# Interleaving the middle's 48 background modulation rows with earlier stages

### What is the reference?

```python
def first_block(x, c, ctx, c_ctx, ada_w, ada_b, ...):
    for l in range(DEPTH):                        # DEPTH = 2
        last = l == DEPTH - 1
        m_lat = jnp.split((silu(c) @ ada_w[l] + ada_b[l])[:, None, :], 6, axis=-1)   # 6 x 1024 columns
        m_ctx = jnp.split(silu(c_ctx) @ ada_w[l] + ada_b[l], 6, axis=-1)
        h = modulate(rmsnorm(x, norm_mix[l]), m_lat[0], m_lat[1])
        hc = modulate(rmsnorm(ctx, norm_mix[l]), m_ctx[0], m_ctx[1])
        ...                                       # projections, rotation, attention, Fourier and pooling branches
        x = x + m_lat[2] * merge(yf, yp, ya, gates, w_out[l])
        h2 = modulate(rmsnorm(x, norm_ffn[l]), m_lat[3], m_lat[4])
        x = x + m_lat[5] * peer(h2, peer_wq[l], peer_keys[l], peer_u[l], peer_v[l])
        ...                                       # the same for ctx when not last
    return x

def reference(...):
    return second_block(first_block(...), mem_2, ...)
```

### What was edited?

Four stages that hosted no rows or few get a pace at which they host many, and the paces of attention, merge and output become shorter, so that the 48 rows are assigned earlier. Nothing is added to or taken from the work.

```diff
         host[0] = sums
-        for stage, pace in zip(mix_late(1), (None, 2.6, None, None, 4.8, 2.0)):
+        for stage, pace in zip(mix_late(1), (1.6, 1.6, 1.6, 1.6, 3.0, 1.5)):
             sums.host(stage, pace)
         turn, out_, norm, back, keys = to_keys(1, 0)
         sums.host(turn)
-        sums.host(out_, 1.8)
+        sums.host(out_, 1.2)
         sums.host(lambda: rest_of_second(sums, 24, 40, 4), None, 32)
         sums.host(norm)
         sums.host(back)
```

### What did one profiled run look like?

One profiled execution on the slowest core, in us unless ns is written; L12 is line 12 of the kernel. 1 busy time (PEld: TensorE's weight loads), 2 busy tenths in 40 slices (PEclk: granted clock), 3 DMA queues, 4 the chain that ended last, 5 costly groups with the idle time before them and its releaser, 6 DMA issues. The chain is left out here.

```text
span 3669.0 us, 30847 instructions
## 1 busy us (share of the span) xinstructions
PE 2754.8 (75%) x8477; PEld 1394.8 (38%) x8477; DVE 2518.5 (69%) x5595; ACT 812.4 (22%) x2047; POOL 1683.0 (46%) x1722
## 2 busy tenths in 40 slices
PE   7998857687788766773187986188608899999998
PEld 3555733123372232221022573032202265576555
DVE  3664878888797687989955458887896536423542
ACT  2242300222123200320032421023003203410341
POOL 2332655675447665776774335667677400000000
PEclk9988878896999888996599898689859999999999
DMA  7543699998999999998999359999999853234322
GB/s 273 173 154 127 216 363 404 387 396 318 370 374 385 372 395 403 409 400 331 410 409 341 122 191 350 407 397 408 407 409 409 349 195 111 102 128 150 133 92 75
DMA packets 353333, 1086.53 MB, mean 296 GB/s; under 512 B 32656, under 2 KB 41356, under 8 KB 352012
## 3 DMA queue, kind: packets, MB, share of 16 engines
q0 software_dynamic: 232592, 849.45, 59.7%
q1 hardware_dynamic: 120572, 235.12, 18.1%
HBM read 1080.21 MB, written 4.24 MB: 296 GB/s over the span
## 5 line engine op out<-in xcount | busy, mean ns | idle before, releaser
L2263 ACT ACTIVATE heads<-common,dots 128x128 f32<-128x128 f32 x768 | 291.4, 399 | 662.1 <-PE psum L2279 506.4
L2229 DVE SCALAR_TENSOR_TENSOR lent<-lent,psum 128x1024 f32<-128x1024 f32 x274 | 325.9, 1218 | 43.4 <-DMA lent<-in_peer_u_dram,picks_u 28.3
L1272 PE MATMUL psum<-ring,turned 128*128 128x512 f32 (+1 forms) x800 | 326.0, 568 | 23.9 <-DVEq L482 6.4
L2319 POOL DMA_INDIRECT lent<-in_peer_u_dram,picks_u x274 | 257.8, 941 | 164.9 <-DVE lent L2229 115.3
L2279 PE MATMUL psum<-lent,heads 128*128 128x512 f32 x524 | 286.5, 640 | 41.4 <-DMA lent<-in_peer_v_dram,picks_u 30.7
L2279 PE MATMUL psum<-proj,heads 128*128 128x512 f32 x374 | 208.7, 652 | 138.3 <-ACT heads L2263 116.0
L2319 POOL DMA_INDIRECT lent<-in_peer_v_dram,picks_u x262 | 255.7, 976 | 105.2 <-issue 39.1
L1724 PE MATMUL psum<-ring,turned 128*128 128x512 f32 x512 | 234.1, 616 | 44.9 <-DVE mixed L1774 18.0
L2279 PE MATMUL psum<-turned,heads 128*128 128x512 f32 x258 | 145.9, 654 | 155.5 <-ACT heads L2263 135.8
L2237 DVE SCALAR_TENSOR_TENSOR psum<-lent,dots,psum 128x512 f32<-128x512 f32 x262 | 197.8, 755 | 86.3 <-DMA lent<-in_peer_v_dram,picks_u 75.6
L2229 DVE SCALAR_TENSOR_TENSOR proj<-proj,psum 128x1024 f32<-128x1024 f32 x195 | 233.8, 1218 | 32.9 <-DMA proj<-in_peer_u_dram,picks_u 25.9
(11 more groups left out here) (400 smaller groups left out, 5383.9 us busy)
## 6 DMA issues: line engine op xcount, KB each, us to landing
ring<-in_w_in_dram SPq DMA_DIRECT2D x37, 2048.0 KB, 10.4
proj<-in_ada_w_dram POOLq DMA_DIRECT2D x20, 1024.0 KB, 6.0
heads<-in_ada_w_dram POOLq DMA_DIRECT2D x20, 1024.0 KB, 5.7
ring<-in_peer_wq_dram SPq DMA_DIRECT2D x10, 2048.0 KB, 10.5
lent<-in_w_in_dram SPq DMA_DIRECT2D x9, 2048.0 KB, 8.0
ring<-in_w_out_dram SPq DMA_DIRECT2D x9, 2048.0 KB, 8.2
lent<-in_w_out_dram SPq DMA_DIRECT2D x5, 2048.0 KB, 8.0
ring<-in_w_mk_dram SPq DMA_DIRECT2D x4, 2048.0 KB, 14.0
```

The lines of the kernel that those rows point to most:

```text
L1272: mm = pe.matmul(psum[:, b % nb, 0:cols], lhs(k, it), w[:, kk, :], start=k == 0, stop=k == k_total - 1)
L2229: dve.scalar_tensor_tensor(out=src, in0=src, scalar=1.0, in1=kept_row, op0=ALU.mult, op1=ALU.mult, accum_out=weight).then_inc(rows_used.se ...
L2263: act.activation(diags[n % DIAGS], ident, ACT.Copy, scale=dots[:, j:j + 1]).then_inc(diag_ready.sem, 1)
L2319: pool.indirect_dma_start(out=row_slot(r), out_offset=None, in_=tables_dram[which], in_offset=bass.IndirectOffsetOnAxis(ap=picks_u[:, t, j ...
```

### How long did it take before?

| | before |
|---|---|
| median of 3 runs | 3676.42 us (3666.54 to 3685.07) |
| span of the profiled execution | 3669.0 us |
| PE busy | 2754.8 us (75%) |
| DVE busy | 2518.5 us (69%) |
| ACT busy | 812.4 us (22%) |
| POOL busy | 1683.0 us (46%) |
| GpSimd adds of modulation rows (L884), whole program | 140 |

### What was expected?

It took the short dependent stages before attention to be bound by whether the rows' weights had landed. 27 us up to the rotation's end, plus 2, minus 4 gave some 25 us: 3701 us, range 3685 to 3717.

### What happened to the run time?

The edit cost 0.79% of the run time.

| | before | changed |
|---|---|---|
| median (5 runs each, same chip) | 3676.42 us (3666.54 to 3685.07) | 3701.61 us (3696.32 to 3708.38) |
| ratio | | 1.0079, 95% interval 1.0061 to 1.0096 |
| span of the profiled execution | 3669.0 us | 3700.2 us |
| PE, DVE, ACT, POOL busy, us | 2754.8, 2518.5, 812.4, 1683.0 | 2765.2, 2513.4, 813.3, 1681.0 |
| mean granted PE clock over the middle | 0.87 | 0.79 |

A forecast was written before the change was run, and what follows sets the result against it.

The forecast's parts named there:

- The norm waits for weights: Norm: nine rows stand ahead of ScalarE's own work and wait for weights, so it ends near 2015.5 instead of 2000.3: +15.
- The projection lasts three us longer: Projection: eight rows are two halves at about 6.3 us each; it ends about 2028, not 2010, +18 in all.
- The rotation is held by three halves at 6.3 us: Rotation: three halves of rows, GpSimd taking about 6.3 us a half; it ends about 2046 instead of 2018.4, +27.
- the other column sums: Ahead of turn and merge: more column sums there add about 2 us.
- rows cost VectorE nothing while they are formed: All hosting stages: ScalarE scales a row (0.62 us), GpSimd adds it (1.27 us), at no cost to VectorE or TensorE.
- Column sums and the output stage: Rest of the modulation and output: 3.52 us of opening column sums given back; freeing TensorE-bound output of rows gives little.
- gives little: Output and key stages: TensorE fills 30.1 of 32.1 and 67.1 of 69.8 us, so freeing them of rows gains little.
- Attention and keys unchanged: Attention's 2.66 us cycle has room for the additional rows; the key stage is TensorE's, so losing rows gives little.

### Why was the prediction right, and where its sizes were off?

The forecast of 3701 us, some 25 us slower, met 3701.61. The cause it named, background rows that stand in ScalarE's program order in short stages ahead of the attention, is the main cause of the loss. Nine rows put into the norm alone made the kernel 0.38% slower, twelve put into the rotation alone 0.40%, and the whole change 0.79% (0.61 to 0.96); with both stages freed of rows in the changed kernel, 0.20% (0.06 to 0.33) was left. What such a row waits for is its weights: in the norm ScalarE stood 9.92 us ahead of the first row until the load landed, and the stage's own work stood behind it. Stage by stage, from the first instruction of one to that of the next, in the profiled executions:

| stage, us | before | changed | difference | predicted |
|---|---|---|---|---|
| norm, with the column sum behind it | 10.98 | 28.16 | +17.2 | +15 |
| projection | 10.09 | 10.89 | +0.8 | +3 |
| rotation, with the column sum behind it | 7.90 | 23.16 | +15.3 | +9 |
| attention | 49.81 | 55.01 | +5.2 | 0 |
| merge and turn | 22.18 | 21.40 | -0.8 | +2, with all additional column sums |
| output with the column sums of the rest | 35.64 | 29.55 | -6.1 | -4 |
| turn back and keys | 69.58 | 74.28 | +4.7 | 0 |
| all of the middle | 233.4 | 268.9 | +35.5 | +25 |

The rows of the table leave out three short stretches that sum to -0.8.

- *The norm waits for weights: right, in kind and size.* Before, the first half was found landed 11 us after its issue, with 3 MB of the next stages' weights issued at the same time. A consumer moved ahead meets that load on its way: ScalarE waited 9.92, 2.89 and 2.34 us. The ninth row, forecast for 23.5 us after the norm's start (2013 less 1989.5), came at 23.8 (2008.73 less 1984.89). Loads of 16 KB instead of 1024 KB took 7.8 us off the norm; GpSimd adds of 16 columns instead of 512 took 0.2. What stays with both cut, 9.1 us over the norm of before, is nine scalings at 0.62 to 0.72 us, the column sum (1.83 in the changed kernel), and waits that even small loads leave: the first was used 5.4 us after its issue and the ninth row still waited 3.17.
- *The projection lasts three us longer: too much.* Its matmuls took 9.90 us, 5.6 of them at a granted clock of 0.50, and the loads landed beside them. With norm and rotation freed of rows, where the projection meets the loads early again, the same eight rows made it 4.5 us longer (14.61).
- *The rotation is held by three halves at 6.3 us: the step that was mis-sized.* It took 23.2 us instead of the 18 that the sum had for it. The cycle was right: a half lands, ScalarE scales it, GpSimd adds it, and only then is the next load into that slot issued. GpSimd issued these reloads at 2016.37, 2022.96, 2029.10 and 2038.66, so two halves took 6.6 and 6.1 us, but the third 9.6: the load issued at 2022.96 was used only at 2032.07, 9.1 us later, with a load of 2048 KB of the output weights, issued at 2023.05, beside it (that this is the reason was not tested). The column sum ahead of the turning is 1.7 us more, which the forecast had counted with the other column sums.

The forecast also said that rows cost VectorE nothing while they are formed. That is wrong, but did not set the end of this stage: beside the adds VectorE's chain grew from 7.3 to 14.6 us, and was done at 2038.5, when ScalarE's last row still waited for its weights until 2044.17 (the changed kernel, VectorE's first and last operation of the rotation, then GpSimd):

```profile
2023.94 0.29 DVE L1455 TENSOR_TENSOR proj<-proj 128x128 f32<-128x128 f32 x1 [3.98 <-PEq L438]
...
2037.14 1.37 DVE L1471 TENSOR_TENSOR mixed<-proj,head_gain 128x128 f32<-128x128 f32 x1
```

```profile
2022.96 0.77 POOL L897 DMA_DIRECT2D heads<-in_ada_w_dram  x1 [0.30 <-POOL gate_rows L884]
...
2032.88 5.48 POOL L884 TENSOR_TENSOR gate_rows<-heads,gate_rows 128x512 f32<-128x512 f32 x4 [3.02 <-ACT heads L866]
...
2038.66 0.77 POOL L897 DMA_DIRECT2D heads<-in_ada_w_dram  x1 [0.30 <-POOL gate_rows L884]
```

Loads of 16 KB gave back 0.9 us, adds of 16 columns 8.0, both together 10.9. With small loads the adds stood in line until 2035.5 and VectorE's chain, held up by them, ended last, at 2037.0; with small adds the stage ended on a load again. So "the data are there or not" is only a part of this stage's story: how long the adds take decides when the next data are asked for. (The Trainium skill, "SBUF — State Buffer", section "Who interferes with whom", says that a VectorE instruction with two SBUF inputs contends with a GpSimd one that reads SBUF, for a port pair that is an exclusive lock. The trace of the changed kernel agrees for the two-input operations: 1.16 to 1.37 us for those held up beside adds of 1.27, and 0.16 to 0.29 for the others. A TENSOR_SCALAR with one input was held up as well, 1.23 us instead of 0.17.)

- *Column sums and the output stage: about right.* The sums that opened the rest, 3.52 us, are gone; two others, 1.83 and 1.84, now stand behind norm and rotation. The output stage gave another 2.4 us that "gives little" had not counted: its first 32 matmul records took 13.97 us instead of 16.35, at a granted clock of 1.00 from the start.
- *Attention and keys unchanged: wrong in the profiled execution.* Both lost time on TensorE at the lower clock. Attention began at a granted clock of 0.50 (1.2 of 2.4 GHz) in both kernels, but left it after 11.8 us before and after 21.6 us changed, with TensorE busy in both:

The kernel before, attention's slow and fast part (window, us, PE, PEld, DVE, ACT, POOL, clock):

```profile
2019.80:2031.60 11.80, 11.63 (x24) 5.14 (x24) 5.11 (x10) 5.91 (x13) 2.62 (x3) 0.50 0.50 189
2031.60:2069.60 38.00, 37.07 (x209) 23.05 (x209) 21.15 (x54) 21.58 (x47) 10.53 (x10) 1.00 0.17 56
```

The changed kernel, the same two parts:

```profile
2048.40:2070.00 21.60, 21.39 (x52) 10.72 (x52) 8.48 (x18) 10.99 (x23) 7.08 (x6) 0.50 0.42 155
2070.00:2103.40 33.40, 32.47 (x190) 20.82 (x188) 18.66 (x46) 20.29 (x43) 13.13 (x12) 1.00 0.20 64
```

Neither the loads nor the adds of the 16 rows in attention explain it alone: with as many rows and loads of 16 KB attention took 50.71 us, with adds of 16 columns 50.24. But the rows as they are cannot be ruled out: of the eight profiled kernels, the two with 16 whole rows there (the changed one, and the one with norm and rotation freed) stayed at 0.50 for about 21 us from attention's start and took 55 us, the other six for about 12 and took 50. Nor does the emptied key stage as such explain its loss: with both cut, and no row behind merge, turn back and keys took 69.58 us as before. What sets the length of the slow part stays open; no run isolated it.

The total fits better than the stages do. In the profiled executions the middle lost 35.5 us, 9.9 of it in those slower clock stretches, but the norm began 4.6 us earlier. Across the eight profiled kernels it began between 1984.9 and 2000.1 us behind the same instructions, so one execution says little to within 10 us, and the medians are 25.2 us apart (the interval of 0.61 to 0.96% is 22 to 35 us). The right sum was helped by errors of both signs: the losses in rotation, attention and keys were forecast too small, that of the projection too large and the gain in output too small. That it came out within 1 us is luck.

### What carries over to other kernels?

Background work in an engine's program order is free only where its operands are already there; a pace in time per row says nothing on that, so look up when each load really lands before assigning consumers to a stage, above all at a stage's start, where its own loads are in flight. Short serial chains make bad hosts, since a row's wait goes straight to the end: 11 and 8 us of norm and rotation became 28 and 23. A long stage bound by another engine is the better host even if it looks crowded: the key stage took 66.65 us with its 13 rows and 66.65 with none, when the norm and the rotation alone were freed in the changed kernel. To find which of two waits holds a stage, cut each alone and then both, and look in the trace at what ended last each time: in the rotation small adds gave back 8.0 us, and from that alone one would have blamed VectorE's delay, though VectorE was done 5.7 us before the last row's weights came.

### What did the runs show of the hardware that was not expected?

- VectorE operations on 128x2 values, 0.16 us each, took 1.16 to 1.73 us beside GpSimd adds of 128x512 (1.27 us each). In the output stage before, a chain of this kind also ran beside rows, but VectorE waited for TensorE behind it (up to 4.63 us at a time). In the rotation such adds lengthened VectorE's chain from 7.3 us to 14.6 in the changed kernel, where a load still ended later, and to 19.8 with loads of 16 KB, where the chain ended last.
- Loads of 16 KB took 1.9 to 7.7 us from issue to landing, 2.0 in the median, and those of 1024 KB in the changed kernel 5.4 to 16.3, 5.6 in the median. (The Trainium skill, "DMA: Bandwidth & Descriptors", section "Anatomy of one DMA — SWDGE (gpsimd) path", gives a fixed part of about 2.0 us; the median agrees, the first loads of a stage do not.)
- With TensorE over 98% busy, the granted clock stayed at 0.50 for 11.8 us in attention before and for 21.6 us in the changed kernel's.
